# Two decoder layers on one core: x fetched in halves, memory turned behind the products, softplus and pass tests moved

## The edit

- x comes in two transfers, one for each tile of tokens, each with a semaphore of its own.
- ScalarE's work on the parameters (softplus of the LRU's lambda, exp of A_log), with its two table loads, leaves the start of the program; it is done in `logs` of the first layer.
- Both engines split one chunk instead of two ahead of the first norm, and the small weights are split earlier.
- TensorE turns the memory's blocks of round j after product j, not before it.
- The last block of the last expert's down projection is summed by output halves; the first half signals `tm_half`, and its output goes through banks of its own.
- VectorE loads the three optional passes' numbers ahead of the last output, and its loop over them is written out; ScalarE loads the pass count itself and waits for the last update of x.

```diff
-            sp.dma_start(x, A["x"][0].rearrange("(t p) n -> p t n", p=P)).then_inc(S("x_in"), 16)
+            for t in range(TT):
+                sp.dma_start(x[:, t, :], A["x"][0].rearrange("(t p) n -> p t n", p=P)[:, t, :]).then_inc(S(f"x_in{t}"), 16)
...
-            def stats(i, src, adds=0):
+            def stats(i, src, adds=0, last=None):
                 for t in range(TT):
+                    if last:
+                        last(t)
                     if adds:
                         act.wait_ge(S("x_done"), TT * (adds - 1) + t + 1)
+                    elif i == 0:
+                        act.wait_ge(S(f"x_in{t}"), 16)
...
             def norm(i, gain, dst):
-                ahead(2)
+                ahead(2 if i else 1)
...
                 if l == 0:
                     a(tmp(5), pt(A_F), ACT.Abs)
                     a(tmp(5), tmp(5), ACT.Exp, scale=-1.0)
+                    act.wait_ge(S("par_in"), 16)
+                    for k in range(DEPTH):
+                        o, o2 = PCOL["gdn_A_log", k][0], PCOL["lru_lambda", k][0]
+                        a(col(lam[k], 2), par[:, o2:o2 + 2], ACT.Abs)
+                        a(col(expa[k], 4), par[:, o:o + 4], ACT.Exp)
+                        a(col(lam[k], 2), col(lam[k], 2), ACT.Exp, scale=-1.0)
...
                     a(tmp(5), tmp(5), ACT.Ln, bias=1.0).then_inc(S("hg_ln"), 1)
+                    for k in range(DEPTH):
+                        a(col(lam[k], 2), col(lam[k], 2), ACT.Ln, bias=1.0).then_inc(S("softplus"), 1)
...
                 def expert_output(q):
-                    act.wait_ge(S("chunk_done"), n_straight + xd(q * XSTEPS + XSTEPS - 1, 1) + 1)
+                    if q == NE - 1:
+                        act.wait_ge(S("tm_half"), 6)
+                    else:
+                        act.wait_ge(S("chunk_done"), n_straight + xd(q * XSTEPS + XSTEPS - 1, 1) + 1)
...
                     for hf in range(2):
+                        if hf and q == NE - 1:
+                            act.wait_ge(S("chunk_done"), n_straight + NX)
...
-            table("exp_and_others")
-            act.wait_ge(S("par_in"), 16)
-            for k in range(DEPTH):
...
-            table("natural_log")
...
             table("sqrt_and_others")
-            act.wait_ge(S("tables_in"), 16)
             act.wait_ge(S("eps"), 1)
-            act.wait_ge(S("x_in"), 16)
...
                 if l == 0:
+                    split_small(0)
                     ahead(SPL)
-                    split_small(0)
...
             table("sqrt_and_others")
-            act.wait_ge(S("x_done"), 11)
-            stats(7, x)
+            count = act.value_load(pass_count[0:1, 0:1], min_val=NE, max_val=NE + SECONDS)
+            stats(7, x, last=lambda t: act.wait_ge(S("ex_x"), count * 4))
...
                     ts(dst[0][:, c, :], turned_x(c), gain(c), ALU.mult).then_inc(S("n_lo"), 1)
+                if i == 0:
+                    split_small(0)
...
+                dve.wait_ge(S("ex_table"), 1)
+                which = [dve.value_load(pass_expert[0:1, NE + o:NE + o + 1], min_val=0, max_val=NE) for o in range(SECONDS)]
                 for hf in range(2):
                     output_lo(hf, 2 * NE - 1 + hf)
                 for hf in range(2):
                     scattered(NE - 1, hf)
-                dve.wait_ge(S("ex_table"), 1)
-                with dve.Fori(0, SECONDS) as o:
-                    which = dve.value_load(pass_expert[0:1, bass.ds(o + NE, 1)], min_val=0, max_val=NE)
-                    with dve.If(which < NE):
+                for o in range(SECONDS):
+                    with dve.If(which[o] < NE):
...
-                count = dve.value_load(pass_count[0:1, 0:1], min_val=NE, max_val=NE + SECONDS)
-                dve.wait_ge(S("ex_x"), count * 4)
...
-                norm(norm_index(l), lambda c: pc("norm_mix", l, c), hT, first_chunk["w_in", l] + 2)
+                norm(norm_index(l), lambda c: pc("norm_mix", l, c), hT, first_chunk["w_in", l] + (2 if l else 1))
...
-            chain.link(lambda: V.memset(col(7), 0.0)).then_inc(S("x_done"), 1)
...
-            def cm_phase(n0, count, i, after):
+            def cm_phase(n0, count, i, after, behind=None):
                 for j in range(count):
                     after(j)
...
                     cmi[0] += 1
+                    if behind:
+                        behind(j)
...
+            def memory_turned(l, j):
+                if l == 0 and 1 <= j <= KT // 2:
+                    pe.wait_ge(S("n_xs"), 2 * (MEM_NORM + 1))
+                    if j > 1:
+                        pe.wait_ge(S("mem_put"), 2 * j - 2)
+                    for c in (2 * j - 2, 2 * j - 1):
+                        for t in range(TT):
+                            tr(ps[:, 4 + c % 2, P * t:P * t + P], mem[:, t, P * c:P * c + P]).then_inc(S("mem_tr"), 1 if t else 0)
...
-                if l == 0 and 1 <= j <= KT // 2:
...
+                def down_last():
+                    s = XS - 1
+                    pe.wait_ge(S("ex_ahi"), s + 1)
+                    for hf in range(2):
+                        for passes in (PASSES[:2], PASSES[2:]):
+                            if hf == 0 and passes == PASSES[2:]:
+                                pe.wait_ge(S("ex_alo"), s + 1)
+                            for i in range(2):
+                                m = xd(s, i)
...
+                                for kk in range(TM_ROWS):
+                                    for a_, b_ in passes:
...
+                        if hf == 0:
+                            ins.then_inc(S("tm_half"), 1)
...
-                        if hf:
+                        if hf and q < NE - 1:
                             pe.wait_ge(S("ex_x"), q * 4 + (t + 1))
...
-                            ins = pe.matmul(ps[:, 6 + t, :], onehT[q % 2][:, P * t:P * t + P], yE[i][:, 512 * hf:512 * hf + 512],
+                            ins = pe.matmul(ps[:, out_bank(q, hf) + t, :], onehT[q % 2][:, P * t:P * t + P], yE[i][:, 512 * hf:512 * hf + 512],
...
-                down(XS - 1)
+                down_last()
...
-                cm_phase(first_chunk["w_in", l], 14, norm_index(l), lambda j: gates_ahead(l, j))
+                cm_phase(first_chunk["w_in", l], 14, norm_index(l), lambda j: gates_ahead(l, j), lambda j: memory_turned(l, j))
```

More of the change, by code:

```diff
@@ L376, in x_raw_before, with out_bank @@
             return n_straight + m - XRAW if m >= XRAW else max([d for d in range(n_loads - RAW, n_loads) if d % RAW == m], default=n_loads) - n_loads + n_straight
+        def out_bank(q, hf):
+            return 0 if q == NE - 1 and hf else 6
         def x_fills(m):
@@ L473, in _ @@
             for t in range(TT):
-                sp.wait_ge(S("x_done"), 12 + t)
+                sp.wait_ge(S("x_done"), 11 + t)
                 sp.dma_start(out[0].rearrange("(t p) n -> p t n", p=P)[:, t], x[:, t, :]).then_inc(S("stored"), 16)
@@ L931, in _ @@
             act.dma_start(par[:, :], A["params"]).then_inc(S("par_in"), 16)
-            table("exp_and_others")
-            act.wait_ge(S("par_in"), 16)
-            for k in range(DEPTH):
[L935 to L938, removed]
-            table("natural_log")
-            for k in range(DEPTH):
-                a(col(lam[k], 2), col(lam[k], 2), ACT.Ln, bias=1.0).then_inc(S("softplus"), 1)
             table("sqrt_and_others")
-            act.wait_ge(S("tables_in"), 16)
             act.wait_ge(S("eps"), 1)
-            act.wait_ge(S("x_in"), 16)
             for l in range(DEPTH):
                 stats(norm_index(l), x, 3 * l)
+                if l == 0:
+                    act.wait_ge(S("par_in"), 16)
                 norm(norm_index(l), lambda c: pc("norm_mix", l, c), hT)
                 if l == 0:
+                    split_small(0)
                     ahead(SPL)
-                    split_small(0)
                     act.wait_ge(S("mem_in"), 80)
@@ L1541, in scattered @@
                         s_ = slice(512 * hf, 512 * hf + 512)
-                        V.scalar_tensor_tensor(out=x[:, t, s_], in0=ps[:, 6 + t, :], scalar=col(ST_GATE + 8 * t + q), in1=x[:, t, s_],
+                        V.scalar_tensor_tensor(out=x[:, t, s_], in0=ps[:, out_bank(q, hf) + t, :], scalar=col(ST_GATE + 8 * t + q), in1=x[:, t, s_],
                                                op0=ALU.mult, op1=ALU.add).then_inc(S("ex_x"), 1)
@@ L1624, in split @@
                                             ALU.subtract).then_inc(S("w_lo"), 1)
-                        expert = dve.value_load(gather_expert[0:1, bass.ds(o + NE, 1)], min_val=0, max_val=NE - 1)
+                        expert = dve.value_load(gather_expert[0:1, NE + o:NE + o + 1], min_val=0, max_val=NE - 1)
                         for t in range(TT):
@@ L2335, in down @@
                         down_rows(ex_hi, ex_lo, m, i, actT[s % 2], j == 0, j == XSTEPS - 1).then_inc(S("chunk_done"), 1)
+                def down_last():
[7 more added lines that the diff above has]
+                                m = xd(s, i)
```

(11 more changed lines are left out.)

## The computation

```python
def reference(x, mem, ...):                      # x (1, 256, 1024), mem (1, 256, 1024), float32
    mem_n = rmsnorm(mem, mem_norm)
    for l in range(2):
        h = rmsnorm(x, norm_mix[l])
        p = h @ w_in[l]                          # split over four mixers, A to D
        ...                                      # B: g = -exp(A_log) * softplus(alpha + dt_bias)
        ...                                      # C: log_a = -8 * r * softplus(-lam)
        x = x + concat(y_a, y_b, y_c, y_d) @ w_out[l]
        x = x + memory_cross_attention(rmsnorm(x, norm_xattn[l]), mem_n, wq[l], wk[l], wv[l], wo[l])
        h = rmsnorm(x, norm_ffn[l])
        if l == 0:
            x = x + swiglu(h, ...)
        else:
            x = x + moe_swiglu(h, ...)           # the best 2 of 8 experts for each token
    return rmsnorm(x, norm_final)
```

## The kernel as it stood

| | |
|---|---|
| median of three runs | 1911.77 us (1910.8 to 1912.44) |
| the profiled execution: its own time | 1911.88 us |
| the profiled execution: its span | 1910.0 us |
| TensorE busy | 1829.3 us, 96% of the span |
| VectorE busy | 1437.8 us, 75% |
| ScalarE busy | 1152.3 us, 60% |
| chain that ended last | PE 91%; DVE 6%; ACT 1%; issue 1% |
| granted TensorE clock | 0.985 |

### One profiled run, no edit

The page is one execution under the profiler, slowest core; times in us unless marked ns, Lnnn a source line. Parts: engine busy times, 40 slices in busy tenths (PEclk is TensorE's granted clock), DMA queues, the critical chain, the costliest instruction groups (busy, mean ns, idle before and its releaser), DMA issues.

```text
span 1910.0 us, 30011 instructions
## 1 busy us (share of the span) xinstructions
PE 1829.3 (96%) x12636; PEld 1574.3 (82%) x12637; DVE 1437.8 (75%) x1487; ACT 1152.3 (60%) x1129; POOL 9.1 (0%) x15
## 2 busy tenths in 40 slices
PE   6999999999999989997899999999999999999996
PEld 6987789999999867795788888888888888888884
DVE  6875654544458876555789999899898998989985
ACT  6565344443444653444477777777777777767774
POOL 0000000000000000000000000000000000000000
PEclk9999999999999989999899999999999999999998
DMA  7512224455555211234699999999999999999992
GB/s 247 160 64 69 68 89 169 145 194 174 193 157 176 88 47 68 89 133 167 233 391 368 371 358 384 365 369 368 362 380 370 364 369 363 379 374 360 363 382 86
DMA packets 240811, 470.73 MB, mean 246 GB/s; under 512 B 12064, under 2 KB 87968, under 8 KB 240672
## 3 DMA queue, kind: packets, MB, share of 16 engines
q1 hardware_dynamic: 239168, 463.93, 68.1%
q0 software_dynamic: 1360, 4.72, 0.7%
q10 hardware_dynamic: 144, 0.11, 0.0%
HBM read 466.62 MB, written 2.10 MB: 245 GB/s over the span
## 4 chain that ended last, share of the span: by engine, by line
PE 91%; DVE 6%; ACT 1%; issue 1%; DVEq 0%; DMA 0%; ACTq 0%
PE ps L2293 32%; PE ps L1724 16%; PE ps L2303 16%; PE ps L1709 15%; PE ps L1744 8%; PE ps L2324 1%; PE ps L1789 1%; DVE MT L978 1%; PE ps L2375 1%; DVE TMP L978 0%; DVE MT L981 0%; DVE MT L1220 0%; PE ps L1814 0%; ACT MT L489 0%; PE ps L2357 0%
## 5 line engine op out<-in xcount | busy, mean ns | idle before, releaser
L1463 DVE TENSOR_TENSOR wlo<-raw,whi 128x2048 fp32r<-128x2048 f32 x140 | 320.7, 2291 | 41.0 <-ACT whi L847 40.9
L847 ACT ACTIVATE whi<-raw 128x2048 fp32r<-128x2048 f32 x140 | 268.9, 1922 | 121.4 <-PE ps L2303 71.3
L991 DVE TENSOR_TENSOR wlo<-raw,whi 128x2048 fp32r<-128x2048 f32 x85 | 194.4, 2288 | 84.1 <-ACT whi L498 83.9
L1463 DVE TENSOR_TENSOR wlo<-PT,whi 128x2048 fp32r<-128x2048 f32 x84 | 192.1, 2292 | 32.8 <-ACT whi L847 32.8
L498 ACT ACTIVATE whi<-raw 128x2048 fp32r<-128x2048 f32 x85 | 162.2, 1908 | 80.0 <-PE ps L1744 31.7
L2293 PE MATMUL ps<-whi,hE_hi 128*128 128x512 f32 x672 | 186.3, 399 | 2.4 <-DVE hE_lo L1534 2.4
L847 ACT ACTIVATE whi<-PT 128x2048 fp32r<-128x2048 f32 x84 | 161.4, 1922 | 35.0 <-PE ps L2293 34.4
L2293 PE MATMUL ps<-wlo,hE_hi 128*128 128x512 f32 x672 | 180.8, 391 | 0.0
L2293 PE MATMUL ps<-whi,hE_lo 128*128 128x512 f32 x672 | 179.8, 389 | 0.0
L2293 PEld LDWEIGHTS ps<-wlo,hE_hi 128*128 128x128 f32 x672 | 126.7, 189 | 27.5
L2293 PEld LDWEIGHTS ps<-whi,hE_lo 128*128 128x128 f32 x672 | 126.2, 188 | 26.8
(11 more groups left out here) (312 smaller groups left out, 3316.9 us busy)
## 6 DMA issues: line engine op xcount, KB each, us to landing
raw<-in_moe_w_up SPq DMA_DIRECT2D x111, 1024.0 KB, 7.1
PT<-in_moe_w_down SPq DMA_DIRECT2D x56, 1024.0 KB, 6.5
PT<-in_moe_w_gate SPq DMA_DIRECT2D x55, 1024.0 KB, 6.8
TMP<-in_moe_w_gate SPq DMA_DIRECT2D x55, 1024.0 KB, 6.6
raw<-in_moe_w_down SPq DMA_DIRECT2D x55, 1024.0 KB, 6.3
raw<-in_w_in SPq DMA_DIRECT2D x28, 1024.0 KB, 5.5
raw<-in_ffn_w_gate SPq DMA_DIRECT2D x11, 1024.0 KB, 5.3
raw<-in_ffn_w_up SPq DMA_DIRECT2D x11, 1024.0 KB, 5.5
```

Source lines behind the costliest of these rows:

```text
L847: nc.scalar.activation(ex_hi[m % XSPL], ex_raw[m % XRAW], ACT.Copy).then_inc(S("w_hi"), 1)
L991: V.tensor_tensor(wlo[i % SPL][:, :], raw[d % RAW][:, :], whi[i % SPL][:, :].bitcast(F32), ALU.subtract).then_inc(S("w_lo"), 1)
L1463: V.tensor_tensor(ex_lo[m % XSPL], ex_raw[m % XRAW], ex_hi[m % XSPL].bitcast(F32), ALU.subtract).then_inc(S("w_lo"), 1)
```

## Forecast, written ahead of the run

TensorE, busy 96% of the span, was taken to bound the kernel. The terms summed as 1911.8 + 2.4 (start) + 0.3 (softplus) - 5.1 (tail) = 1909.4 us; the prediction was 1909.3 us, range 1905.0 to 1913.0.

## On the chip

Run time went up by 0.51%.

| | before | after |
|---|---|---|
| median, five runs each | 1911.77 us (1910.8 to 1912.68) | 1920.69 us (1919.15 to 1922.88) |
| ratio after / before | | 1.0051, 95% interval 1.004 to 1.0062 |
| the profiled execution: its own time, its span | 1911.88, 1910.0 us | 1922.45, 1920.5 us |
| TensorE busy | 1829.3 us | 1834.8 us |

The account below looks back on a forecast made before the run.

Parts of the forecast that it names:

- The softplus: In the logarithms: the moved softplus adds some 1.7 us of ScalarE work, nearly all where TensorE is the limit: +0.3 us.
- The prediction's first premise: Whole kernel: TensorE is busy 96% of the span, so the change acts only where it waits, at start and tail.
- The start: Up to product 2: product 1 starts 5.4 us earlier, but product 2 at 38.7 against 38.0; with slow clock, +2.4 us.
- 1.7 forecast: After the wait ahead of product 2: an idle TensorE comes back slowly, adding 1.7 us.
- the gap ahead of it: Before product 1: the small product no longer waits 1.83 us for wsm_lo.
- the earlier end of product 0: At the start: product 0 ends 2.9 us earlier, part of product 1 starting 5.4 us earlier.
- The tail: After the last product: without VectorE's 4.56 us of empty pass tests, the Square starts at 1895.7 instead of 1900.85: -5.1 us.
- The strongest way to the other side: Four memory rounds: evacuation ahead of a split delays each product 1.5 us more, about 1915 us; slower by over 0.2%: 0.09.

## Review

### Why the prediction was wrong

The main cause of the slowdown is the place of the moved softplus. VectorE needs the softplus of the parameters in round 9 of the first projection (round j is what each engine does beside product j), and its next weight split stands behind that step. The change has ScalarE make it in round 12. VectorE stood idle for 19.02 us, and the weight rest (wlo) of product 12, which before was ready 8.3 us ahead of its product, came late. TensorE, which had not waited for a weight there, idled 10.23 us and ran about half of product 12 at the lower clock: product 13 ended 14.5 us later than before, 13.0 us of it from this wait (10.2 us idle, 2.2 us from the clock, and 0.6 us by which product 12 had overlapped the work ahead of it). Moved alone into the kernel before, the softplus made it 1.0075 times as long (interval 1.0054 to 1.0096), 14 us by the medians. Put back to the start in the changed kernel, it gave 0.9993 (0.998 to 1.0005) in place of 1.0051; put behind the memory's statistics, still off the start but ahead of round 9, 0.9985 (0.9973 to 0.9997). So by the last of these the rest of the change gains some 3 us (0.6 to 5).

Point by point:

- The softplus was priced at +0.3 us: 1.7 us of ScalarE work in a stretch where TensorE is the limit. This is the step that failed, by 12.7 us. The work was sized well (six instructions from 106.01 to 107.4 us and two logarithms of 0.2 us, 1.8 us in all), but the move was read as added work on the producer, and who waits for the result was not looked up. The prediction's first premise, that the change can only act where TensorE waits already, hid it: the move made a wait where there had been none. The wait sits in VectorE's round 9, three rounds ahead of the new place, and the stretch was TensorE's only as long as VectorE made its splits ahead of time.
- The start was forecast at +2.4 us, product 1 starting 5.4 us earlier and more than that lost again, and it came to +1.5 us. The mechanism was right: product 1 starts 6.3 us earlier, and a chain then stands behind it that ran beside it before (ScalarE evacuates the turned memory and makes the next whi, VectorE makes the wlo and copies the small product's result, TensorE turns that copy), so that TensorE idles 5.36 us and returns at the lower clock. From the start of product 2 to that of product 3 it took 8.10 us instead of 6.19, 1.9 us more (1.7 forecast); after the same wait, with the softplus behind the memory's statistics, it was 1.3 us more, so that the close hit is partly luck. Product 2 came 1.5 us earlier than forecast: product 1 started 0.8 us earlier than forecast, mainly since the small product took 2.95 us in place of 4.44 (the forecast priced only the gap ahead of it, and took 2.9 us for the earlier end of product 0, which was 2.45), and the chain behind it was 0.6 us shorter. With the memory turned ahead of the products again, in the changed kernel, TensorE idled 4.57 us ahead of product 1 instead, product 13 ended 0.9 us earlier, and the time did not move beyond its interval (1.0054, 1.0037 to 1.0071): on which side of the product the memory is turned matters by less than these times can tell.
- The tail was forecast at -5.1 us: with VectorE's 4.56 us of empty pass tests gone, ScalarE's own tests and its table load set when the final Square starts. It came to -5.3 us from the last turn of the experts to the end, and in that order: ScalarE's 3.36 us of tests, the load of 1.28 us, then the Square, 12.3 us after the last turn in place of 17.6. This is read from traces; the tail was not run alone.
- The strongest way to the other side was named as late splits in the four memory rounds, 1915 us. TensorE did not wait ahead of products 3 to 6, so the splits there delayed none. The time was longer for another reason, which no rival held.

The sum 1911.8 + 1.5 + 13.0 - 5.3 is 1921.0 us, and 1920.69 was measured.

### What to carry to other kernels

Before work is moved to a later place, list everyone who waits for its result and the place in each waiter's own program: the price is the wait of the earliest consumer and of all that stands behind that consumer in its order, less the lead that it had on the engine that bounds the kernel, and not the length of the work moved. Here 1.8 us of work moved, VectorE waited 19.02 us, and TensorE, with 8.3 us of lead used up, 10.23 us. A stretch in which one engine is busy all the time bears extra work on the others only while their results still come ahead of need. And an early start that runs into a chain of fixed length is worth what is left at the end of the chain: the 6.3 us won at product 1 were 1.5 us lost at product 6, 1.9 us of it the lower clock after the wait.

### What the runs showed of the hardware

TensorE paid twice for the two long waits, once idle and once at the lower clock. After 10.23 us of idle time, product 12 took 8.4 us from its start to that of product 13 (114.14 to 122.53), 6.15 before the change: 2.2 us more for the same matmuls. The granted clock shows it, in the stretch from 100 to 130 us of the kernel before and of the kernel after (stretch, its length, then busy us and count of PE, PEld, DVE, ACT and POOL, then the clock, the DMA share and GB/s):

```profile
100.00:130.00 30.00, 29.75 (x331) 26.28 (x332) 21.74 (x49) 20.25 (x35) 0.00 (x0) 1.00 0.20 63
```

```profile
100.00:130.00 30.00, 19.52 (x154) 17.83 (x154) 18.18 (x34) 15.52 (x30) 0.00 (x0) 0.77 0.21 70
```

Narrower stretches of the kernel after show the two levels, 0.50 behind the wait and 1.00 later:

```profile
114.00:119.00 5.00, 4.86 (x23) 4.89 (x24) 4.86 (x6) 0.66 (x2) 0.00 (x0) 0.50 0.60 210
...
121.00:128.00 7.00, 7.00 (x61) 7.00 (x60) 6.33 (x14) 0.60 (x1) 0.00 (x0) 1.00 0.37 130
```

Eight matmuls took 2.05 and 1.91 us after the wait, and 1.12 us from 120.62 us on. By the Trainium skill, page "TensorE: Matmul & The Clock Gate", section "What's actually happening", there are two levels, 1.2 and 2.4 GHz, the lower one is the resting state, and activity releases it. The trace agrees: a granted clock of 0.50 (1.2 GHz) and 1.91 us after the idle time, 1.00 (2.4 GHz) and 1.12 us from 121 us on.

The second payment is not fixed by the length of the wait. After the same 10.23 us, product 12 took 2.2 us more in the changed kernel, 2.1 with the memory turned ahead again, and 1.1 with the softplus moved and nothing else; after the same 5.36 us, product 2 with its turns took 1.9 us more in the changed kernel and 1.3 with the softplus behind the memory's statistics.

A table load of ScalarE took 1.28 us and nothing beside it: the instruction ahead ended at 103.32 us, the load ran from 103.33, the next one started at 104.63. The Trainium skill, page "ScalarE: Activation LUTs", section "What ACT_TABLE_LOAD costs", gives 1283 ns for the load, as here, and about 1380 ns more for a drain with every switch to another set; this load, between two activations, shows no such second part.
